# State space groups of a hybrid layer: results made one slot earlier, and the walk begun in the last slot

### What does this kernel compute?

```
xbc = silu(dwconv_centred(xbc, conv_w, conv_b))          # 8 groups: 256 x, 128 B, 128 C channels
xs, bm, cm = split(xbc)
dt = softplus(dt_raw + dt_bias);  a = dt * A             # two directions, 32 heads
y_forward  = scan: h = exp(a) h + B (dt x),  y = C h     # context first, then the 2048 latents
y_backward = the same over the flipped sequence, self term dropped
ys = y_forward + y_backward + D * xs
ys = ys * silu(z)
ys = ys * rsqrt(mean(ys * ys over the group) + eps)
```

### What was edited?

The change reorders `stage_s`; the arithmetic stays.

- The first three weight transfers of `stage_s` are issued by Pool in `stage_p`, behind that of `wdt`; the tiles `wx` and `wz` are allocated ahead of both stages.
- Projections of a block take the first three of its four slots (blocks 0 and 1, 2, 3 and 4, none). The z units stand in slots 3, 7, 11 and 15, where they stood in slots 7, 11, 15 and behind.
- `scores(c + 2)` stands ahead of the next slot's work, and between the two z units where there are some. Forward products and updates are for chunk `c + 4` in three of four slots, at the slot's end.
- `root` and `finish` follow their pair of chunks a slot or two later, those of pairs 6 and 7 in the walk.
- Steps 0 and 1 of the walk are issued on TensorE in slot 15 ahead of the z units. Backward products use banks 5 and 4. The exponents and decays of chunks 0 and 1 are made before and within the walk, with the squares of pair 7 and the projections at later steps (8, 10, 11, 13, 15). The forward steps are four (1, 2, 3, 6) where they were three.
- `Sb32` has four buffers where it had two; `dD` has two, with a scratch tile `dDt` of its own, and `skip_weights` stands in slot 6.

The diff, cut: the list `units`, the stores, and lines that only follow a renamed buffer are left out.

```diff
@@ -920,6 +920,10 @@
+                pool.dma_start(out=wx[0][:], in_=w_in_v[:, :, 8192 + 16 * 128:8192 + 17 * 128]).then_inc(*ct.slot("ws", 0, 0, 0))
+                pool.dma_start(out=wx[1][:], in_=w_in_v[:, :, 8192:8320]).then_inc(*ct.slot("ws", 1, 0, 1))
+                pool.dma_start(out=wz[:], in_=w_in_v[:, :, 6144:6400]).then_inc(*ct.slot("ws", 2, 0, 4))
@@ -938,7 +942,7 @@
             Sf_st = [sb("Sf_st%d" % i, [128, 256], BF16, ph) for i in range(2)]
-            Sb32 = [sb("Sb32_%d" % i, [128, 256], F32, ph) for i in range(2)]
+            Sb32 = [sb("Sb32_%d" % i, [128, 256], F32, ph) for i in range(4)]
@@ -954,12 +958,11 @@
             ysT = [sb("ysT%d" % i, [128, 2, 256], BF16, ph) for i in range(2)]
-            wz = sb("wzS", [128, 8, 256], BF16, ph)
-            wx = [sb("wxS%d" % i, [128, 8, 128], BF16, ph) for i in range(2)]
...
             onesb = sb("onesb", [128, 128], BF16, ph)
-            dD = sb("dD", [128, 2, 4, 128], BF16, ph)
+            dD = [sb("dD%d" % i, [128, 2, 4, 128], BF16, ph) for i in range(2)]
+            dDt = sb("dDt", [128, 4, 128], F32, ph)
@@ -977,34 +980,40 @@
                 if k < 3:
-                    out = [("p", g, k, b) for b in ((0, 1), (2,), (3,), (4,))[j]]
+                    out = [("p", g, k, b) for b in ((0, 1), (2,), (3, 4), ())[j]]
                 elif k == 3:
-                    out = [("p", g, k, j)]
+                    out = [("p", g, k, b) for b in ((0,), (1,), (2, 3), ())[j]]
...
                     out.append(("t", g, c // 4 - 1, c % 4))
-                if c in (7, 11, 15):
-                    out += [("z", g, (c - 7) // 4, 0), ("z", g, (c - 7) // 4, 1)]
+                if c % 4 == 3:
+                    out += [("z", g, c // 4, 0), ("z", g, c // 4, 1)]
@@ -1088,8 +1102,8 @@
                             pe.wait_ge(*ct.at("Dec", g, c - 1, d))
-                        else:
-                            pe.wait_ge(*ct.at("badd", g, 16 - d))
+                        elif g > 0:
+                            pe.wait_ge(*ct.at("Dec", g - 1, 15, d))
@@ -1100,9 +1114,8 @@
                         pe.wait_ge(*ct.at("Ms", g, c - 1))
-                    elif g > 0:
-                        pe.wait_ge(*ct.at("Ms", g - 1, 15))
-                    if c == 0:
+                    else:
+                        pe.wait_ge(*ct.at("badd", g, 15))
@@ -1111,9 +1124,8 @@
                         pe.wait_ge(*ct.at("gi", g, c - 1))
-                    elif g > 0:
-                        pe.wait_ge(*ct.at("gi", g - 1, 15))
-                    if c == 0:
+                    else:
+                        pe.wait_ge(*ct.at("badd", g, 16))
@@ -1169,9 +1181,9 @@
                     elif g > 0:
-                        pe.wait_ge(*ct.at("Dec", g - 1, 15, s))
+                        pe.wait_ge(*ct.at("gi" if s == 0 else "Ms", g - 1, 15))
                     pe.wait_ge(*ct.at("xwb", g, s))
-                    pe.matmul(bank(s % 2)[:, 0:256], lhsT=XB[g % 2][:, bwd_tiles[s], 256:384], rhs=xwb[s % 4][:], start=True, stop=True).then_inc(*ct.step("bmm", g, s))
+                    pe.matmul(bbank(s)[:, 0:256], lhsT=XB[g % 2][:, bwd_tiles[s], 256:384], rhs=xwb[s % 4][:], start=True, stop=True).then_inc(*ct.step("bmm", g, s))
@@ -1188,40 +1200,50 @@
                                 inter(G, c + 1)
-                            if c < 14:
+                            outputs(G, c)
+                            if c >= 4 and c % 4 == 0:
                                 fwd_state(G, c + 3)
-                            if c >= 2 and c % 2 == 0:
-                                squares(G, c // 2 - 1)
-                            outputs(G, c)
-                        for u in slot_units(G + 1, c):
+                        new = slot_units(G + 1, c)
+                        for u in new:
...
                                 transposes(u)
-                            else:
+                        if G >= 0:
+                            if c >= 2 and c % 2 == 0:
+                                squares(G, c // 2 - 1)
+                            if c < 14 and (c % 4 != 3 or G == 7):
+                                scores(G, c + 2)
+                            if c < 13 and c % 4 != 3:
+                                fwd_state(G, c + 4)
+                        if c == 15 and G < 7:
+                            back_state(G + 1, 0)
+                            back_state(G + 1, 1)
+                        for u in new:
+                            if u[0] == "z":
                                 z_unit(u)
-                        if G >= 0 and c < 14:
-                            scores(G, c + 2)
-                    if G < 7:
-                        z_unit(("z", G + 1, 3, 0))
-                        z_unit(("z", G + 1, 3, 1))
-                    if G >= 0:
-                        squares(G, 7)
+                                if u[3] == 0 and G >= 0 and c < 14:
+                                    scores(G, c + 2)
                     if G == 7:
+                        squares(7, 7)
...
                     g = G + 1
-                    for s in range(17):
-                        back_state(g, s)
-                        if s in (2, 4, 6):
-                            fwd_state(g, s // 2 - 1)
-                        if s in (6, 8, 10, 12, 14) and g < 7:
-                            project(("p", g + 1, 0, (s - 6) // 2))
...
                     exponents(g, 0)
+                    for s in range(17):
+                        if s >= 2:
+                            back_state(g, s)
+                        if s in fwd_steps:
+                            fwd_state(g, fwd_steps.index(s))
+                        if s == 8 and G >= 0:
+                            squares(G, 7)
+                        if s in raw_steps and g < 7:
+                            project(("p", g + 1, 0, raw_steps.index(s)))
+                        if s == 9:
+                            exponents(g, 1)
...
                     inter(g, 0)
-                    exponents(g, 1)
@@ -1311,41 +1333,37 @@
                                 decays(G, c + 2)
-                            if c >= 2 and c % 2 == 0:
-                                root(G, c // 2 - 1)
-                        new = slot_units(G + 1, c)
-                        for u in new:
+                            if c >= 3 and c % 2 == 1:
+                                root(G, (c - 3) // 2)
+                            if c < 14:
+                                fwd_copy(G, c + 2)
+                        if c % 4 == 3 and G < 7:
+                            conv(G + 1, c // 4)
+                        for u in slot_units(G + 1, c):
...
                                 xb_copy(u)
-                        if G >= 0 and c < 14:
-                            fwd_copy(G, c + 2)
+                            else:
+                                z_silu(u)
...
                             square(G, c // 2)
-                        if c in (3, 7, 11) and G < 7:
-                            conv(G + 1, c // 4)
-                        for u in new:
-                            if u[0] == "z" and c < 15:
-                                z_silu(u)
...
                     g = G + 1
-                    conv(g, 3)
-                    for blk in (2, 3):
-                        for fc in range(2):
-                            z_silu(("z", g, blk, fc))
-                    if G >= 0:
-                        root(G, 7)
...
                         back_copy(g, s)
-                        if s in (5, 7):
-                            fwd_copy(g, (s - 5) // 2)
-                        if s in (6, 8, 10, 12, 14) and g < 7:
-                            raw_copy(("p", g + 1, 0, (s - 6) // 2))
-                    decays(g, 0)
-                    decays(g, 1)
+                        if s in (4, 5):
+                            fwd_copy(g, s - 4)
+                        if s == 6:
+                            decays(g, 0)
+                        if s == 9 and G >= 0:
+                            root(G, 7)
+                        if s - 1 in raw_steps and g < 7:
+                            raw_copy(("p", g + 1, 0, raw_steps.index(s - 1)))
+                        if s == 12:
+                            decays(g, 1)
@@ -1446,24 +1464,30 @@
                                 scaled_inter(G, c + 1)
-                            if c < 14:
+                            if j == 0 and c >= 4:
                                 fwd_update(G, c + 3)
-                            if c >= 2 and c % 2 == 0:
-                                finish(G, c // 2 - 1)
+                            if c >= 4 and c % 2 == 0:
+                                finish(G, c // 2 - 2)
...
                             tap(G + 1, k, j + 1)
-                    if G >= 0:
-                        finish(G, 7)
+                        if G >= 0 and c < 13 and j < 3:
+                            fwd_update(G, c + 4)
                     if G == 7:
+                        finish(7, 6)
```

(29 more changed lines are left out.)

70 lines of the change are left out of this document (38 added, 32 removed).

### Where does the old version spend its time?

How to read it: one execution, slowest core, us unless ns; L and a number is a source line. 1 busy time by engine, 2 the same in 40 slices (tenths; PEclk the granted TensorE clock), 3 DMA queues, 4 the chain that set the end, 5 groups by cost and what they waited for, 6 DMA issues and landing times.

```text
span 2613.3 us, 37545 instructions; the slowest of 8 cores (2584.7 to 2613.3 us)
## 1 busy us (share of the span) xinstructions
PE 2048.6 (78%) x11496; PEld 1005.0 (38%) x11496; DVE 1374.8 (53%) x1891; ACT 1072.6 (41%) x1886; POOL 575.7 (22%) x616
## 2 busy tenths in 40 slices
PE   7729989989896368778687786768778574999996
PEld 7614444444444123333233333333333231444442
DVE  0262545555553367767576776867767570111125
ACT  0123445353532245545455464544546342232213
POOL 0002333333331031121312213121221310001225
PEclk9759999999986788878787797978888677999999
DMA  5372104040100401111110111101110017356232
GB/s 157 112 170 33 19 20 56 21 57 21 29 21 21 61 9 22 22 18 19 16 25 15 24 19 18 19 15 25 19 22 11 8 24 211 66 123 158 58 145 113
DMA packets 161921, 131.84 MB, mean 50 GB/s; under 512 B 40210, under 2 KB 152850, under 8 KB 161299
## 3 DMA queue, kind: packets, MB, share of 16 engines
q1 hardware_dynamic: 93090, 97.86, 11.9%
q0 software_dynamic: 68640, 31.59, 10.8%
HBM read 134.27 MB, written 26.74 MB: 62 GB/s over the span
## 4 chain that ended last, share of the span: by engine, by line
PE 53%; DVE 17%; issue 13%; ACT 8%; DMA 4%; POOL 2%; POOLq 2%; DVEq 1%; SPq 1%; ACTq 0%
PE ps_all L1628 7%; PE ps_all L1073 7%; PE ps_all L379 6%; PE ps_all L368 4%; PE ps_all L1620 4%; PE ps_all L1082 4%; PE ps_all L195 3%; DVE s_acc L1363 3%; PE ps_all L1097 3%; PE ps_all L1095 2%; DVE s_Ms L1373 2%; POOLq L129 2%; DVE s_gi L1382 2%; PE ps_all L401 1%; DMA s_wst<-w_ret_o 1%
## 5 line engine op out<-in xcount | busy, mean ns | idle before, releaser
L1073 PE MATMUL ps_all<-s_hT,s_wxS 128*128 128x512 bf16 (+1 forms) x1216 | 320.9, 419 | 109.0 <-DVE s_Sf L1438 47.3
L1363 DVE SCALAR_TENSOR_TENSOR s_acc<-s_raw,s_vecs,s_acc 128x2308 f32<-128x2308 f32 (+1 forms) x128 | 328.0, 2563 | 7.5
L379 PE MATMUL ps_all<-s_wR,s_hT 128*128 128x512 bf16 x1088 | 258.7, 390 | 12.1 <-ACT s_Gs L543 11.8
L1628 PE MATMUL ps_all<-s_yB,s_wo 128*128 128x512 bf16 x1024 | 234.0, 382 | 22.6 <-ACT s_wo L1653 22.6
L1073 PEld LDWEIGHTS ps_all<-s_hT,s_wxS 128*128 128x128 bf16 x1216 | 124.2, 110 | 254.3 <-issue 168.8
L1248 ACT ACTIVATE s_raw<-ps_all 128x512 f32<-128x512 f32 (+1 forms) x152 | 85.2, 561 | 308.1 <-PE ps_all L1073 305.1
L1373 DVE TENSOR_TENSOR s_Ms<-ps_all,s_Dec 128x1024 bf16<-128x1024 f32 x128 | 156.1, 1219 | 81.0 <-PE ps_all L1108 52.1
L1502 POOL TENSOR_TENSOR s_xwf<-s_XB,s_wall 128x256 bf16<-128x256 bf16 x136 | 103.8, 764 | 410.5 <-PE ps_all L1180 409.9
L1502 POOL TENSOR_TENSOR s_xwb<-s_XB,s_wall 128x256 bf16<-128x256 bf16 x136 | 118.7, 883 | 281.2 <-ACT s_XB L1290 149.6
L1082 PE MATMUL ps_all<-s_hT,s_wzS 128*128 128x512 bf16 x512 | 137.2, 429 | 49.4 <-ACT s_szT L1267 41.6
L379 PEld LDWEIGHTS ps_all<-s_wR,s_hT 128*128 128x128 bf16 x1088 | 106.4, 100 | 139.1 <-issue 42.6
(11 more groups left out here) (208 smaller groups left out, 3856.5 us busy)
## 6 DMA issues: line engine op xcount, KB each, us to landing
s_wst<-w_mod SPq DMA_DIRECT2D x12, 1024.0 KB, 5.2
s_xt<-x SPq DMA_DIRECT2D x16, 512.0 KB, 4.2
s_wR<-w_in POOLq DMA_DIRECT2D x8, 1024.0 KB, 13.1
yrT_scr<-s_yT SPq DMA_DIRECT2D x32, 256.0 KB, 2.4
s_wxS<-w_in POOLq DMA_DIRECT2D x32, 256.0 KB, 4.4
ysT_scr<-s_ysT SPq DMA_DIRECT2D x64, 128.0 KB, 1.9
s_yB<-yrT_scr SPq DMA_DIRECT2D x4, 2048.0 KB, 17.5
s_wst<-w_ret_o SPq DMA_DIRECT2D x32, 256.0 KB, 3.1
```

What stands on the lines that cost most here:

```text
L379: ins = pe.matmul(ps, lhsT=hT[:, kc, tt * 128:(tt + 1) * 128], rhs=wR[2 if kind == "v" else 3][:, kc, :], start=(kc == 0), stop=(kc == 7))
L1073: ins = pe.matmul(ps[:, 0:w], lhsT=wx[k % 2][:, kc, :], rhs=hT[:, kc, t0:t0 + w], start=(kc == 0), stop=(kc == 7))
L1363: dve.scalar_tensor_tensor(out=acc[:, u:2308], in0=raw[k % 2][:, u + kk:2308 + kk], scalar=wk, in1=acc[:, u:2308], op0=ALU.mult, op1=ALU.a ...
L1628: ins = pe.matmul(bank(u % 2), lhsT=wo[n % 2][:, kc, f * 128:(f + 1) * 128], rhs=yB[:, tb, kc, :], start=(kc == 0), stop=(kc == 15))
```

### How long did it take before?

| | us |
|---|---|
| median of 3 runs | 2615.11 (2610.62 to 2617.4) |
| the profiled execution, its own time | 2614.35 |
| its span on the slowest core (core 7) | 2613.3 |
| spans of the eight cores | 2584.7 to 2613.3 |
| mean granted TensorE clock, by core | 0.861 to 0.877 |

### What was expected?

No engine was full; VectorE and TensorE both had holes, VectorE's from waits at seams and in slots. From 2614.35 us: -20.4 first weights, -9.0 first walk, -77 seams, -66.5 slots, +1.6 and -2 ends, giving 2441 us, range 2400 to 2480.

### Did it help?

Faster: a run takes 7.3% less time than it did.

Against the kernel before, the changed one takes 0.9272 of the time (95% interval 0.9252 to 0.9291), which is 2423 us for 2613.2. Its four runs reach from 2421.68 to 2544.94 us, since in some executions the cores of a die run at a lower clock; the ratio and all that follows leave those out. The forecast was 2441: 18 us too many, inside its own range of 2400 to 2480.

What follows compares the result with a forecast made beforehand.

Steps and rivals of the forecast that it cites:

- First weights: Start of the state space stage: earlier weight transfers let TensorE project at about 869.7, -20.4 us.
- First walk: Prologue: with two steps ahead of the z units on TensorE, the first walk starts sooner, -9.0 us.
- Seams: Between groups: the walk starts right after gated, 29.5 us for 40.5, -11.0 each, -77 over seven.
- Slots: Sixteen slots of a turn: root and score waits go, smaller new costs come; -9.5 a turn, -66.5 over seven.
- Clock: In the slots: TensorE stretches at 1.2 GHz become waits, +5.0 us a turn, of zero to 12.
- The rival of a clock that rises with density: Slots and walk run at clock 1.00, so the 5.0 us and both seam waits vanish; 2375 us, chance 0.13.
- Root waits: Slots 4, 8 and 12: finish takes a root two slots old, so 10.2 us a turn go.
- Score waits: Slots 8 and 12: scores come between the two z units, so 7.6 us a turn go.
- Ends: First walk's saved wait against its new costs, +1.6 us; last group, its slots already paced by VectorE, -2 us.
- The rival in which TensorE is the bound: TensorE limits at the present clock; slots save 4.5 us, seams 6, giving 2512 us; chance 0.15.
- the one in which holes only move: Every removed wait returns for scores, inter or a bank; only 29 us ahead of the loop stay, 2585; chance 0.06.
- the slower one: TensorE's clock falls in the slots to a mean of 0.60, turn 176 us, 2725 us; chance 0.04.

Runs made afterwards that it cites:

- walk_behind_z: The changed kernel with walk steps 0 and 1 issued behind the two z units of slot 15 instead of ahead; 0.9267 of the kernel before.
- w_only: The kernel before with only the first three weight transfers moved into the preparation; 0.9930 of the kernel before.
- walk_steps: The changed kernel with the walk's forward steps at 2, 3, 4, 6, exponents of chunk 1 at step 7, decays of chunk 0 at 5; 0.9276 of before.
- finish_first: The changed kernel with squares and root of pair 7 and finish of pairs 6 and 7 ahead of the walk again; 0.9362 of the kernel before.
- old_roots: The changed kernel with squares, root and finish in their old slots, only pair 7 staying in the walk; 0.9562 of the kernel before.
- score_behind_z: The changed kernel with the score of slots 3, 7 and 11 behind both z units; 0.9244 of the kernel before.
- skip_in_walk: The changed kernel with skip_weights (dD) at step 3 of the walk instead of slot 6; 0.9322 of the kernel before.
- z1_next_slot: The changed kernel with the second z unit of slots 3, 7 and 11 moved behind the next slot's outputs; 0.9424 of the kernel before.
- spread_score: The changed kernel with its walk laid out anew (earlier projections, exponents, decays) and the score behind both z units; 0.9201 of before, 2398 us.

### Why was the prediction right, and where not?

**First weights.** Charged -20.4, bounds -15 to -21. Alone it is -18 (-13 to -23), and TensorE starts at 867.5, ahead of the 870 that I gave. Right. The cost through `ssdc` didn't show: its first matmul starts at 834.4 in the change, for 834.23.

**First walk.** Start -30.9 in all for -29.4: the first projection is 22.7 us earlier, the wait of 9.09 is gone, and 0.9 is lost between. So the size was right, and the reason given for it was wrong. With the two steps behind the z units the wait is gone as well (walk_behind_z), on all eight cores. "Two steps ahead of the z units" therefore carries nothing. What is left is that one z pair stands ahead of the walk, where there were two with a silu between them; w_only, which keeps the old order, keeps the wait (8.6 to 9.3 us by core). No run moves the pairs back alone.

**Seams.** 29.5 forecast, 29.8 measured. The mechanism at step 2 came out as worked out, in time (1.50 us) and in who holds whom, and walk_steps took 1.0 of it away. That the rest comes out right is luck, two errors that cancel. The late waits were put at 3.0 us and are 6.4 in the seam shown; the walk without waits was put at 25.0 (24.6 and 0.4 to `masked`) and is 31.4 - 1.5 - 6.4 = 23.5 in it, since the 22.4 taken from the earlier trace rows already held 1.1 us of waits for products. The saving was put at 11.0 and is 9.4 because I took one seam of 40.5 us for seven whose mean is 39.2; taken from the mean turn, it also left the slots 115.5 where they are 116.5 on the mean. And "after `gated` the walk can start at once, as `finish` 6 and 7 move into it" names the smaller cause: that move is worth 3.2 of the 9.4 (finish_first).

**Slots.** The term that was mis-sized: -9.5 forecast, -13.0 measured, 25 us over seven turns and so more than the whole miss of 18. Its parts, in the turn whose slots went from 117.6 to 102.7:
- *Clock*, +5.0 charged, next to nothing measured: apart from those for `inter`, VectorE's waits for TensorE in the slots are 0.5 us. The slots run at 0.95, not 0.83. I kept a reserve for stretches at 1.2 GHz, and such stretches nearly vanish. The rival of a clock that rises with density was right for the slots and wrong for the walk (0.67).
- *Root waits*, -10.2, all gone. old_roots shows 6.7 per turn in the slots and 2.3 in the seam, 9.0 together, so the size nearly held, although it appeared at other places.
- *Score waits*, -7.6, all gone, but the reason given ("scores come between the two z units") is wrong: score_behind_z keeps all but 1.3 of it. By the rows of TensorE shown there it may be the projection that no longer stands ahead of the z pair; no run moved it back, so at 53 us in seven turns this is the largest part whose cause stays open.
- *Waits for `inter`*, +3.9 charged. 4.8 stand there, 1.3 of which the kernel before had: +3.5. Right.
- *dD*, +1.0 charged, not seen: without dD the slots are 0.3 us longer on the mean of eight cores, not shorter (skip_in_walk).
- *Not charged*: Pool's forward products now run beside the multiplies of `fwd_update`. Lines of VectorE and Pool in the slots, before (to 1423.8) and after (1229.3 to 1331.9), with count, busy us, mean ns and idle time ahead:

```profile
L1433 DVE TENSOR_TENSOR s_Tf<-s_Sf,s_ET 128x256 f32<-128x256 f32 x14 | 6.0, 431 | 0.0
```

```profile
L1502 POOL TENSOR_TENSOR s_xwf<-s_XB,s_wall 128x256 bf16<-128x256 bf16 x12 | 9.8, 816 | 49.2 <-PE ps_all L1180 49.1
```

```profile
L1451 DVE TENSOR_TENSOR s_Tf<-s_Sf,s_ET 128x256 f32<-128x256 f32 x13 | 7.9, 609 | 0.0
```

```profile
L1522 POOL TENSOR_TENSOR s_xwf<-s_XB,s_wall 128x256 bf16<-128x256 bf16 x14 | 17.6, 1260 | 54.4 <-PE ps_all L1192 54.4
```

13 x (609 - 431) ns = 2.3 us a turn of VectorE, 16 us in all. The mean hides two kinds: six of the thirteen take 0.83 or 0.84 us, each beside a product of Pool, and seven take 0.41 or 0.42. The Trainium skill (SBUF — State Buffer, Who interferes with whom) has a VectorE instruction with two SBUF inputs and a GpSimd one that reads SBUF contend for a shared read interface. The rows agree: the multiply reads two tiles of SBUF, and the add behind it, which reads one from the accumulation memory, stays at 421 ns. I had applied it to the moved dD and not to the moved products.

Together, with 0.9 us of a wait for decays that also went: -1.6 - 10.2 - 7.6 - 0.9 + 3.5 + 2.3 = -14.5, for -14.9 in that turn.

**Ends.** The last group was put at -2 and is -6.4. It too waited for the root before (4.3 us), for `inter` (5.4) and for the decays of chunk 1 (0.9), which I had left out by calling its slots paced by VectorE.

**What would show it.** `masked` comes 25.6 to 31.3 us behind the last `gated`, 29.8 on the mean. The turn of 133.5 lies inside 128 to 145, the waits for root and scores are gone, and the clock of the slots is above 0.83. The rival in which TensorE is the bound gave the slots 4.5 us, and they save 13; the one in which holes only move gave nothing, and 157 of the 198 us come from the turns; the slower one needed a clock of 0.68 in the slots.

### What carries over to other kernels?

Take the mean of all repeats of a stretch as the base of a saving, and take the waits out of a stretch before adding new ones to it. When a part of a change is credited with a wait, ask what else in the change shortens the same chain: three of my attributions (the score's place, the moved `finish`, the two steps ahead of the z units) fell to one run each, though the total stood. Read a stretch on all eight cores before a difference of one or two us is given a cause. A product moved on Pool has to be checked against the two-input instructions that VectorE runs at its new place, each one, and not only against those named in the plan.

### What was not expected of the hardware?

- TensorE's clock rose as the holes closed: the same sixteen slots, with the same work, went from 0.83 (TensorE busy 97.15 of 117.6 us) to 0.95 (87.96 of 102.6). Over seven turns four runs line up: in sixteen slots VectorE waits 20.6 us for TensorE and ScalarE at a clock of 0.86 (before), 13.9 at 0.91 (z1_next_slot), 12.5 at 0.91 (old_roots) and 5.6 at 0.94 (the change). spread_score, with 5.3 at 0.92, shows that the waits alone don't set it, and no run changes the clock of the slots by itself. (The Trainium skill, TensorE: Matmul & The Clock Gate, Part 1, has the rate halved after idleness and full after sustained work; here the trace agrees in the slots.)

```profile
1306.20:1423.80 117.60, 97.15 (x667) 46.23 (x666) 94.02 (x95) 60.59 (x101) 18.81 (x19) 0.83 0.15 22
```

- Matmuls with an unused result, twelve to a walk, held the clock at 0.87 to 0.91 in stretches where it had been 0.50. Where the order of the work was poor that gave 2.1 us a seam on the mean of eight cores; with a better order 0.5, and the time was the same.
